# HGRN2 gate stage on 8 cores: running sums of the gate logs carried as one row, and another order of VectorE's work and of the fourth weight panel

### Which function is being tuned?

```python
f = lb[d] + (1.0 - lb[d]) * sigmoid(h @ w_in[:, gate d])    # per token and channel
k, log_f = 1.0 - f, log(f)
b = cumsum(log_f)                                          # along the tokens of a direction
state = sum over tokens s of (k_s * exp(b_last - b_s)) v_s^T, per head
x = x + gate * (rmsnorm(o_f + o_b) * silu(z)) @ w_out
...
x = x + gate * pool_mixer(rmsnorm(x) modulated)
return rmsnorm(x)
```

### What does the change do?

The sum over all tokens before a tile is now one row of 512 for each half (tensor row, in partition 0). Row 0 of a unit's gate logs is set aside and replaced with the carried row ahead of the split into high and low part, and the first row of the triangular matrices' "own" part is set to ones, so that the own sum holds the total too. The rest sums stay for the first tile of slots 0 and 7 alone; in slot 7 a rank-one matmul with a row of ones adds the carried row. VectorE makes the new row from row 0 of the bank, the row set aside and, in slots below 3, the two direction flags; GpSimd's subtraction against r_cur is gone. The clamp is now taken on the group's PSUM bank and frees it. For second tiles of slots 1 to 5 the own sums stand at the end of a group, and their keys and states one tick later. VectorE's other work in a tick has another order. In the opening the last quarter's panel order, the loads and cuts of the fourth panel (n = 3) and the norms of tiles 2 and 3 move; ScalarE does the quarter's modulation ahead of a panel's rounding.

```diff
@@ -119,7 +119,7 @@
 def has_rest(u):
     _, slot, o, _, _ = GROUPS[UNITS[u]]
-    return o == 0 or slot < NOTHER
+    return o == 0 and slot in (0, CTXB)
 V_AT = {}
@@ -133,10 +133,16 @@
     return g + 4 if g < 2 else g
+def turned_late(u):
+    _, slot, o, _, _ = GROUPS[UNITS[u]]
+    return o == 1 and 1 <= slot < NOTHER - 1
 OWN_TICK = {u: tick_of(g) + 2 for u, g in enumerate(UNITS)}
 REST_TICK = {u: tick_of(g) + 3 for u, g in enumerate(UNITS) if has_rest(u)}
-KEY_TICK = {u: tick_of(g) + (3 if u in (4 * CTXB + 2, 4 * CTXB + 3) else 2) for u, g in enumerate(UNITS)}
-U_TICK = {u: tick_of(g) + (5 if u // 4 == CTXB else 3) for u, g in enumerate(UNITS)}
+KEY_TICK = {u: tick_of(g) + (3 if turned_late(u) or u in (4 * CTXB + 2, 4 * CTXB + 3) else 2) for u, g in enumerate(UNITS)}
+U_TICK = {u: tick_of(g) + (5 if u // 4 == CTXB else 4 if turned_late(u) else 3) for u, g in enumerate(UNITS)}
 def units_at(ticks, t):
@@ -152,6 +158,30 @@
         X_OPS["own", _u] = len(X_OPS) + 1
+ROW_IN, ROW_OUT, CARRY, CARRY_OF = {}, {}, {}, {}
+_last, _free = {}, [2, 3, 4]
+for _u, _g in enumerate(UNITS):
+    _, _slot, _o, _half, _ = GROUPS[_g]
+    if _slot == CTXF and _o == 0:
+        if _half == 0:
+            _free = [2, 3, 4]
+        _last[_half] = (_half, None)
+    if 0 < _slot < CTXB or _slot == CTXF or _slot == CTXB and _o == 0:
+        ROW_IN[_u], CARRY_OF[_u] = _last[_half]
+    if _slot == 0 and _o == 1 or 0 < _slot < CTXB or _slot == CTXF and _o == 0:
+        ROW_OUT[_u] = _free.pop(0)
+        if _u in ROW_IN and ROW_IN[_u] > 1:
+            _free.append(ROW_IN[_u])
+        _last[_half] = (ROW_OUT[_u], _u)
+for _t in range(G_HEAD):
+    for _u in units_at(KEY_TICK, _t):
+        if _u in ROW_OUT:
+            CARRY[_u] = len(CARRY) + 1
 CHUNK_AT = {}
 for _d in range(2):
     for _n in range(NCH - 1):
...
@@ -239,13 +269,13 @@
         st_b = place("st_b", [P, D], FP32)
         work_at = cursor[0]
-        r_cur = place("r_cur", [P, D], FP32)
-        r_fwd = place("r_fwd", [P, D], FP32)
+        row = place("row", [P, 5, HALF], FP32)
         e_t = place("e_t", [P, 2, HALF], FP32)
-        l_t = place("l_t", [P, 2, HALF], FP32)
+        l_t = place("l_t", [P, HALF], FP32)
+        g_t = place("g_t", [P, 2, HALF], FP32)
         lf_at = cursor[0]
-        lf_hi = place("lf_hi", [P, 3, HALF], FP32R)
-        lf_lo = place("lf_lo", [P, 3, HALF], BF16)
+        lf_hi = place("lf_hi", [P, 2, HALF], FP32R)
+        lf_lo = place("lf_lo", [P, 2, HALF], BF16)
         keys_at = cursor[0]
         k_til = place("k_til", [P, 2, HALF], FP32)
         v_at = cursor[0]
...
@@ -371,7 +401,7 @@
             g -= {NOPEN: 6, NOPEN + 1: 6, NOPEN + 2: 4}.get(g, 3)
             kind, slot, o, half, _ = GROUPS[g]
             if kind == "F":
-                e.wait_ge(s["f_g"], UNIT_OF[g] + 1)
+                e.wait_ge(s["f_clamp"], UNIT_OF[g] + 1)
             elif kind == "V":
                 e.wait_ge(s["v_out"], V_OF[g] + 1)
             elif half < 2:
@@ -403,16 +433,16 @@
         def norms(t):
-            return {4: [2], 6: [3]}.get(t, []) if t < 8 else chunk_jobs(t, 2)
+            return {0: [2], 7: [3]}.get(t, []) if t < 8 else chunk_jobs(t, 2)
         def spreads(t):
-            return {6: [3]}.get(t, []) if t < 8 else chunk_jobs(t, 2)
+            return {7: [3]}.get(t, []) if t < 8 else chunk_jobs(t, 2)
         def chunk_mods(t):
             if t < 8:
-                return {4: [2], 6: [3]}.get(t, [])
+                return {7: [3]}.get(t, [])
             slot, pos = divmod(t - {CTXB: 6}.get(t // 8, 2), 8)
             return [2 * slot + 2 + pos] if pos < 2 and 0 <= slot <= CTXB else []
...
@@ -434,7 +466,7 @@
         def weight_pieces(t):
             if t < 4:
-                return [(OPEN, t)]
+                return [(OPEN, q) for q in range(4)] if t == 0 else []
             slot, pos = divmod(t + 1, 8)
             if slot in range(1, NVAR + 1) and pos < 4:
                 return [(2 + 2 * slot + pos // 2, 2 * (pos % 2) + i) for i in range(2)]
@@ -518,9 +550,10 @@
                     sp.dma_start(tri_in[:, :, :], consts[:, 1:5, :]).then_inc(s["const_in"], 16)
                 if q == 2:
                     load_natural(2)
-            for q in range(4):
+            load_piece(PIECE_OF["w", OPEN, 0])
+            load_turned(2)
+            for q in range(1, 4):
                 load_piece(PIECE_OF["w", OPEN, q])
-            load_turned(2)
             load_natural(3)
             load_turned(3)
...
@@ -589,18 +623,9 @@
             for t in range(G_HEAD):
                 if t in UNIT_OF:
                     u = UNIT_OF[t]
-                    slot, half = GROUPS[t][1], GROUPS[t][3]
                     pool.wait_ge(s["f_hi"], u + 1)
-                    pool.tensor_tensor(lf_lo[:, u % 3, :], e_t[:, u % 2, :], lf_hi[:, u % 3, :].bitcast(FP32), ALU.subtract
+                    pool.tensor_tensor(lf_lo[:, u % 2, :], e_t[:, u % 2, :], lf_hi[:, u % 2, :].bitcast(FP32), ALU.subtract
                                        ).then_inc(s["f_lo"], 1)
-                    if slot > 0:
-                        pool.wait_ge(s["f_g"], u + 1)
-                        pool.wait_ge(s["r_done"], 2 * (min(slot, NOTHER) - 1) + half + 1)
-                        r = r_fwd if slot == CTXF else r_cur
-                        pool.tensor_tensor(l_t[:, u % 2, :], r[:, half * HALF:(half + 1) * HALF], l_t[:, u % 2, :], ALU.subtract
-                                           ).then_inc(s["f_gr"], 1)
                 for n, q in weight_pieces(t):
                     if n > OPEN:
                         cut_rest(n, q)
@@ -755,8 +780,8 @@
             cut_round(OPEN_PANEL[2], 0)
             for q in range(1, NQ):
                 cond_row(q)
+                first_mod(q)
                 cut_round(OPEN_PANEL[0], q)
-                first_mod(q)
                 if q == NQ - 1:
                     chunk_stats(2)
                 cut_round(OPEN_PANEL[1], q)
@@ -765,35 +790,38 @@
             def key_exp(u):
                 act.wait_ge(s["kk"], u + 1)
-                need(act, "u_done", u - 1)
-                act.activation(k_til[:, u % 2, :], l_t[:, u % 2, :], ACT.Exp).then_inc(s["kt"], 1)
+                act.activation(k_til[:, u % 2, :], k_til[:, u % 2, :], ACT.Exp).then_inc(s["kt"], 1)
             for t in range(G_HEAD):
                 kind, slot, o, half, _ = GROUPS[t]
                 ps = group_bank(t)
+                pieces = weight_pieces(t)
+                ahead = 2 if t == 0 else 0
+                for n, q in pieces[:ahead]:
+                    cut_round(n, q)
                 for k_u in units_at(KEY_TICK, t):
                     key_exp(k_u)
-                act.wait_ge(s["grp_done"], t + 1)
                 if kind == "F":
                     u = UNIT_OF[t]
+                    act.wait_ge(s["f_clamp"], u + 1)
                     need(act, "f_lo", u - 1)
-                    act.activation(e_t[:, u % 2, :], ps[:, :], ACT.Exp, scale=-1.0).then_inc(s["f_exp"], 1)
+                    act.activation(e_t[:, u % 2, :], g_t[:, u % 2, :], ACT.Exp, scale=-1.0).then_inc(s["f_exp"], 1)
+                    act.wait_ge(s["f_exp"], u + 1)
+                    need(act, "f_lf", u)
+                    need(act, "f_g", u)
+                    act.activation(l_t[:, :], e_t[:, u % 2, :], ACT.Ln, bias=1.0).then_inc(s["f_l1"], 1)
                 else:
+                    act.wait_ge(s["grp_done"], t + 1)
                     tile = tile_of(slot, o)
                     c = slice(half * HALF, (half + 1) * HALF)
                     if 1 <= slot < CTXF:
                         act.wait_ge(s["u_done"], UNIT_AT[slot - 1, o, half] + 1)
                     if slot == 9:
                         act.wait_ge(s["sq_done"], NCHUNK)
-                        act.wait_ge(s["f_gr"], 4 * (CTXB - 1) + 4)
+                        act.wait_ge(s["f_hi"], UNIT_AT[CTXF, 0, 1] + 1)
                     dst = v_own[tile][:, c] if slot == 9 else v_sb[:, tile, c]
                     act.activation(dst, ps[:, :], ACT.Copy).then_inc(s["v_out"], 1)
-                if kind == "F":
-                    act.wait_ge(s["f_clamp"], u + 1)
-                    need(act, "kt", u - 1)
-                    act.activation(l_t[:, u % 2, :], e_t[:, u % 2, :], ACT.Ln, bias=1.0).then_inc(s["f_l1"], 1)
                 if kind == "F":
                     act.wait_ge(s["f_m"], u + 1)
                     act.activation(e_t[:, u % 2, :], e_t[:, u % 2, :], ACT.Ln, bias=1.0).then_inc(s["f_l2"], 1)
...
@@ -1113,6 +1142,7 @@
                     step(dve.tensor_scalar(lbv[:, :], lb_row[:, 0, :], col[:, C_FF:C_FF + 1], None, ALU.mult))
                     step(dve.scalar_tensor_tensor(lbv[:, :], lb_row[:, 1, :], col[:, C_FB:C_FB + 1], lbv[:, :],
                                                   ALU.mult, ALU.add))
+                cut_rest(OPEN_PANEL[2], q)
             def bound_row(slot):
@@ -1142,40 +1172,67 @@
```

(158 more changed lines are left out.)

1 line of the change is left out of this document (removed).

### Where does the old version spend its time?

How to read it: one execution, slowest core, us unless ns; L and a number is a source line. 1 busy time by engine, 2 the same in 40 slices (tenths; PEclk the granted TensorE clock), 3 DMA queues, 4 the chain that set the end, 5 groups by cost and what they waited for, 6 DMA issues and landing times.

```text
span 778.4 us, 10993 instructions; the slowest of 8 cores (764.7 to 778.4 us)
## 1 busy us (share of the span) xinstructions
PE 722.1 (93%) x4007; PEld 535.8 (69%) x4056; DVE 466.8 (60%) x748; ACT 419.9 (54%) x808; POOL 378.0 (49%) x297
## 2 busy tenths in 40 slices
PE   4888799999989999999999999996999999889986
PEld 2454576766766777776777777765999997557964
DVE  2547755865656758568577714623668767382664
ACT  2425767456654453454444554535788887364623
POOL 0000165485565203204123574663888788859860
PEclk9999799999999999999999999999999999999999
DMA  8995635144062452462432042045344434466501
GB/s 247 279 275 172 213 97 192 60 163 135 28 211 86 153 182 85 177 215 83 163 136 99 36 142 76 0 136 196 117 144 145 138 110 131 149 205 201 168 1 54
DMA packets 37477, 108.96 MB, mean 140 GB/s; under 512 B 3504, under 2 KB 12976, under 8 KB 37424
## 3 DMA queue, kind: packets, MB, share of 16 engines
q1 hardware_dynamic: 37424, 108.26, 42.5%
HBM read 107.20 MB, written 1.05 MB: 139 GB/s over the span
## 4 chain that ended last, share of the span: by engine, by line
PE 36%; POOL 22%; DMA 12%; issue 11%; DVE 10%; ACT 8%; SPq 1%; POOLq 0%; DVEq 0%; ACTq 0%
PE bank L1480 8%; PE bank L1481 8%; POOL w_lo L586 7%; POOL w_lo L584 7%; PE bank L1490 7%; DMA raw<-w_pan 6%; POOL l_t L602 3%; DMA xnat<-x_nat 3%; POOL lf_lo L595 2%; ACT w_hi L700 2%; PE bank L1661 2%; PE bank L1500 2%; DMA raw<-ada_late 1%; PE bank L1501 1%; ACT xt L683 1%
## 5 line engine op out<-in xcount | busy, mean ns | idle before, releaser
L1480 PE MATMUL bank<-w_hi,h_hi 128*128 128x512 f32 x560 | 234.4, 419 | 7.5 <-ACT w_hi L700 4.4
L1481 PE MATMUL bank<-w_hi,h_lo 128*128 128x512 f32 x560 | 220.6, 394 | 0.0
L595 POOL TENSOR_TENSOR lf_lo<-e_t,lf_hi 128x512 bf16<-128x512 f32 x36 | 46.4, 1288 | 295.5 <-DVE lf_hi L1208 295.5
L584 POOL TENSOR_TENSOR w_lo<-raw,w_hi 128x512 bf16<-128x512 f32 x84 | 115.6, 1376 | 41.7 <-ACT w_hi L700 41.6
L700 ACT ACTIVATE w_hi<-raw 128x1024 fp32r<-128x1024 f32 x92 | 95.4, 1051 | 74.4 <-DMA raw<-w_pan 74.3
L1490 PE MATMUL bank<-w_lo,h_bf 128*128 128x512 bf16 x537 | 131.4, 383 | 2.4 <-POOL w_lo L586 1.0
L1480 PEld LDWEIGHTS bank<-w_hi,h_hi 128*128 128x128 f32 x560 | 106.3, 190 | 38.7 <-ACT w_hi L700 5.6
L1481 PEld LDWEIGHTS bank<-w_hi,h_lo 128*128 128x128 f32 x560 | 106.5, 190 | 22.8 <-issue 0.7
L586 POOL TENSOR_TENSOR w_lo<-raw,w_hi 128x512 bf16<-128x512 f32 x84 | 115.0, 1369 | 0.0
L1490 PEld LDWEIGHTS bank<-w_lo,h_bf 128*128 128x128 bf16 x560 | 53.8, 99 | 58.0 <-issue 6.5
L1500 PE MATMUL bank<-h_hi,w_hi 128*128 128x256 f32 x320 | 82.6, 296 | 3.0 <-ACT v_own L791 2.7
(11 more groups left out here) (224 smaller groups left out, 1238.3 us busy)
## 6 DMA issues: line engine op xcount, KB each, us to landing
raw<-w_pan SPq DMA_DIRECT2D x92, 512.0 KB, 3.7
raw<-ada_late SPq DMA_DIRECT2D x36, 512.0 KB, 4.2
acc<-w_pan SPq DMA_DIRECT2D x20, 512.0 KB, 7.2
xt<-x_turn SPq DMA_DIRECT2D x18, 512.0 KB, 4.5
ada_ring<-ada SPq DMA_DIRECT2D x16, 512.0 KB, 10.8
xnat<-x_nat SPq DMA_DIRECT2D x16, 512.0 KB, 4.8
x<-x_nat SPq DMA_DIRECT2D x2, 512.0 KB, 7.3
wg<-w_grp SPq DMA_DIRECT2D x1, 1024.0 KB, 8.2
```

The costliest lines, as they stand in the source:

```text
L584: pool.tensor_tensor(w_lo[:, b, 2 * q, :], raw(i)[:, 0:HALF], w_hi[:, b, 2 * q, :].bitcast(FP32), ALU.subtract)
L595: pool.tensor_tensor(lf_lo[:, u % 3, :], e_t[:, u % 2, :], lf_hi[:, u % 3, :].bitcast(FP32), ALU.subtract).then_inc(s["f_lo"], 1)
L1480: pe.matmul(dst, hi[:, k, c], w_hi[:, b, k, :], start=(k == 0), stop=False)
L1481: pe.matmul(dst, lo[:, k, c], w_hi[:, b, k, :], start=False, stop=False)
```

### How fast was the old version?

| | before |
|---|---|
| median of 3 runs | 786.72 us (781.7 to 790.37) |
| profiled execution | 780.16 us |
| span of its slowest core | 778.4 us |
| TensorE busy | 722.1 us (93%) |
| VectorE busy | 466.8 us (60%) |
| ScalarE busy | 419.9 us (54%) |
| GpSimd busy | 378.0 us (49%) |
| mean DMA rate | 140 GB/s |

### What was predicted before the run?

The prediction took TensorE to bound the head, where most of the change acts. From 786.7 us it took 11 us net of matmuls and 2 us in the opening, giving 773.7, predicted as 774 us, range 765 to 784.

### Faster or slower?

Faster: a run takes 3.0% less time than it did.

| | before | changed |
|---|---|---|
| median | 788.55 us (4 runs, 781.7 to 792.79) | 763.27 us (4 runs, 761.77 to 816.56) |
| ratio | | 0.9701, 95% interval 0.9612 to 0.9791 |
| profiled execution | 780.16 us | 761.77 us |
| spans of the cores | 764.7 to 778.4 us | 753.1 to 760.0 us |
| the same two kernels on a second chip | 785.02 us | 769.3 us, ratio 0.9793, 0.9685 to 0.9901 |

The changed kernel is faster by 16 to 25 us, depending on the chip and on the draw of runs of before, which scatter by 11 us. The profiled pair differs by 18.4 us.

The account below looks back on a forecast made before the run.

Parts of the forecast that it names:

- net matmul time in the head: Head: 28 removed matmul pairs save 12.9 us, less 2 us for two added matmuls; net 11 us.
- the opening: Before the head: fourth-panel pieces cut earlier save part of a 3.7 us wait and low clock, 0 to 8 us, 2 taken.
- Direction and bottleneck: Head: TensorE sets the time, busy 59.75 of 60 us; whole kernel faster by over 1% at chance 0.77.
- waits for a normalised tile: Head: TensorE's waits above 110 us named only 3.7 us for a normalised tile; no gain was credited.
- The price of a removed "rest" sum: Head: four matmuls took 0.92 us, so one removed pair is 0.46 us and 28 pairs are 12.9 us.
- The two rank-one matmuls: Context slot: two added fp32 matmuls cost an allowed 2 us, with no profile row showing one.
- VectorE's longer chain: Gate ticks: chain reaching TensorE, 1 us for each of 28 units, plus opening waits, gives 809 us; slower: 0.07.

### Why the forecast gain was too small

The forecast was 774 us, by 11 us of net matmul time in the head and 2 us in the opening, with a range of 765 to 784; 763.3 us was measured, below the range (769.3 us on a second chip, inside it). The main cause that the forecast lacked is the new order of the tiles' loads and diagonals in the head, which it put at nothing. With this part alone undone in the changed kernel, it took 794.2 us instead of 769.3 on the same chip. With this part alone put into the kernel before, the mean of cores 4 to 7 fell by 5.8 us and the slowest of them from 779.6 to 770.0 us.

- **Direction and bottleneck: right.** TensorE sets the time of the head. Its busy time fell from 722.1 to 711.9 us, and nothing behind the head changed: 307.3 and 307.6 us from the last gate groups to the end.
- **The term that was missing: the order of the tiles' loads and diagonals.** The prediction read 3.7 us of waits for a normalised tile on one core, took them for small and gave the change no credit for them. It called TensorE full by two stretches of 60 us; from 140 to 260 us it was idle for 4.3 us, and by core its waits for normalised tiles ran from 0.2 to 6.1 us. Before, VectorE stood 16.1 us from 140 to 250 us in front of diagonals whose tile statistics came late; the norm stood behind it, and TensorE waited up to 2.9 us at a time for it. With the order undone in the changed kernel ScalarE's statistics waited 8.61 us for the tile's load, which stood behind two weight pieces; with the load early and only the diagonals put back, the two slots from tick 16 to 32 took 49.4 us each instead of 54.9 and 54.4. The order is worth about as much on its own as the matmuls (5.8 against 6.8 us on the mean over a die's cores), and it is the condition for the rest, since the change moves keys to a place behind the odd tile's diagonal: undone in the changed kernel it cost 18.4 us on that mean, and the kernel was slower than before.
- **The price of a removed "rest" sum, a pair of matmuls of 0.46 us: right; its worth: sized too high.** With 26 of the 28 pairs put back as pure TensorE work the kernel took 774.3 us instead of 769.3 on the same chip, and the mean core, as the mean over a die's cores is called here, took 6.8 us more (9.6 us between ticks 6 and 64 of the profiled execution), not 12. Slots 2 to 4 (a slot is eight ticks) grew by the full 1.8 us for four pairs, slots 5 and 6 by 1.0 and 1.3 us, because there TensorE had waits or idle time that took them in. The two rank-one matmuls, allowed 2 us, took 2.2 to 2.6 us:

```profile
L1713 PE MATMUL bank<-row,ones x4: 587/640/692, 414.2 to 423.4; 1*128 1x512 f32 x4
```

  The net term was thus worth 4 to 7 us instead of 11. That the forecast came as near as it did is luck in part: a term too large stood in for one that was missing.
- **The opening, allowed 2 us of 0 to 8: not resolved.** With the old opening put into the changed kernel a core took 1.1 us more on the mean, which is within the scatter, and the ratio to before was 0.9808 instead of 0.9793. The wait of 3.7 us for the fourth panel's high part shrank to 1.6 us in the profile of the changed kernel, but waits of 2.3 us for VectorE's reading of a sum and 1.4 us for a diagonal came in the ticks behind.
- **VectorE's longer chain: the threat did not come true.** VectorE is 67% busy instead of 60, and slots 2 and 3 run with 0.1 us of idle TensorE. With the tiles' order undone the same two slots had 3.6 and 3.4 us of it: what reached TensorE was not the length of VectorE's chain but what it stood in front of.

The parts do not add up exactly. On the mean core, 6.8 us for the pairs less about 2.4 for the rank-one matmuls, 5.8 for the order and 1.1 for the opening are 11.3 us, beside 14.8 us measured (774.9 to 760.1). Each part is uncertain by about 2 us, and the order is worth more together with the later keys than in the kernel before; the rest of the change (the row on VectorE, the bank freed after the clamp, the later keys) was not run by itself. The slowest core, which sets the metric, gained a little more than the mean: on that chip the slowest of four stood 6.2 us over their mean before and 4.7 us after. With the new order alone in the kernel before this distance went from 6.9 to 3.1 us, as the waits for the norm, which differed among the cores, were gone.

What stays open: where the remaining 3.5 us come from, and why the times of a kernel scatter by 10 us among executions (780.6 to 791.1 us before and 764.4 to 774.0 us changed, on the second chip).

### What carries over to other kernels?

Read the waits of the bottleneck engine on several cores, and read behind each the engine that released it: an engine that is 60% busy can stand 16 of 110 us in front of instructions whose data is late, with urgent work queued behind it. When a change moves work in an in-order engine, look at what it now stands behind; its companion edits to the load order may be worth as much as the work it removes, as here with 5.8 against 6.8 us. A removed matmul is worth its full time only in stretches where the engine has no waits left to absorb it.

### What did the runs show of the hardware?

One-row operations were as long here as 128-row ones, and one that shared its time with a GpSimd instruction took three times as long. In the changed kernel:

```profile
97.06 0.67 DVE L1186 TENSOR_TENSOR row<-bank,row 1x512 f32<-1x512 f32 x1
97.77 0.47 DVE L1192 TENSOR_SCALAR row<-row,col 1x512 f32<-1x512 f32 x1
...
101.45 0.67 DVE L1213 TENSOR_TENSOR k_til<-bank,g_t 128x512 f32<-128x512 f32 x1
...
107.72 1.42 DVE L1192 TENSOR_SCALAR row<-row,col 1x512 f32<-1x512 f32 x1
```

```profile
107.59 1.28 POOL L618 TENSOR_TENSOR w_lo<-raw,w_hi 128x512 bf16<-128x512 f32 x1
```

The same operation took 0.47 us with GpSimd idle and 1.42 us while GpSimd cut a panel; an addition or subtraction that reads a bank took 0.67 us with one row and with 128. The Trainium skill, "SBUF — State Buffer", section "SBUF: two separate sides", calls the port pair that VectorE (for instructions that use both of its port pairs, or read two operands from SBUF) and GpSimd share an exclusive lock held for a whole instruction; by that rule the later one waits for GpSimd's end. These rows come near it: GpSimd's instruction ran for another 1.15 us when VectorE's began, and VectorE's was 0.95 us longer than alone.

With the old opening in the changed kernel the granted clock was at its lower level (1.2 GHz) for 7.7 us more ahead of tick 16, TensorE was busy for 6.2 us of them, and tick 16 came 1.7 us later. The Trainium skill, "TensorE: Matmul & The Clock Gate", section "Terms", prices a throttled stretch at about its length times the share of clock lost; that makes an estimate of 3.8 us here. This run shows less, and waits inside the slow stretches explain only part of it. The two openings differ in their waits too, so the price of the low clock alone is not shown.
